# Sums of squares on four column groups, the norm's root and reciprocal on 136 columns, and another order for TensorE in the router's dispatch

**Trace summary.** One profiled execution on the slowest core, in us unless ns is written; L12 is line 12 of the kernel. 1 busy time (PEld: TensorE's weight loads), 2 busy tenths in 40 slices (PEclk: granted clock), 3 DMA queues, 4 the chain that ended last, 5 costly groups with the idle time before them and its releaser, 6 DMA issues. The chain is left out here.

```text
span 2533.2 us, 39454 instructions
## 1 busy us (share of the span) xinstructions
PE 2237.6 (88%) x16101; PEld 1190.0 (47%) x16101; DVE 765.4 (30%) x1724; ACT 469.9 (19%) x1026; POOL 215.7 (9%) x265
## 2 busy tenths in 40 slices
PE   6999599897999999999747989698899999999964
PEld 4874265595533333333235766478633333333333
DVE  3452367514211111111174312541511111111118
ACT  2120244303211111111103112100411111111100
POOL 0000100000111111111100000000011111111100
PEclk8999698898999999999978999889999999999987
DMA  7310576503899999999472310030599999999945
GB/s 259 111 45 23 184 267 217 200 1 130 328 412 404 399 421 390 381 413 400 189 282 68 67 50 17 0 100 10 233 360 393 407 400 420 378 397 393 391 171 230
DMA packets 163296, 629.63 MB, mean 249 GB/s; under 512 B 44928, under 2 KB 54944, under 8 KB 113452
## 3 DMA queue, kind: packets, MB, share of 16 engines
q1 hardware_dynamic: 133484, 548.81, 56.0%
q0 software_dynamic: 28384, 76.08, 7.7%
q10 hardware_dynamic: 1248, 2.23, 0.2%
HBM read 593.40 MB, written 62.87 MB: 259 GB/s over the span
## 5 line engine op out<-in xcount | busy, mean ns | idle before, releaser
L1455 PE MATMUL ps<-w,hgT 128*32 128x512 f32 x6016 | 674.1, 600 | 37.4 <-issue 31.2
L1455 PEld LDWEIGHTS ps<-w,hgT 128*32 128x32 f32 x6016 | 192.2, 111 | 448.1 <-issue 433.1
L1471 PE MATMUL ps<-w,hidT 128*32 128x512 f32 x3008 | 342.2, 595 | 2.9 <-DVE y L1585 1.9
L1578 DVE SCALAR_TENSOR_TENSOR hidq<-ps,gate,silu 128x256 f32<-128x256 f32 x94 | 45.5, 484 | 586.3 <-ACT silu L1544 577.7
L1544 ACT ACTIVATE silu<-ps 128x256 f32<-128x256 f32 x92 | 35.2, 383 | 823.3 <-PE ps L1455 823.3
L1471 PEld LDWEIGHTS ps<-w,hidT 128*32 128x32 f32 x3008 | 88.5, 109 | 187.1 <-issue 185.7
L1325 POOL DMA_INDIRECT hg<-h_rows,from_row x92 | 93.2, 1013 | 929.7 <-DVE gate L1573 876.5
L1585 DVE COPY y<-ps 128x512 f32<-128x512 f32 x92 | 63.6, 692 | 338.4 <-PE ps L1471 338.4
L416 PE MATMUL ps<-hT,ring 128*128 128x272 f32 x512 | 123.0, 399 | 10.0 <-DMA ring<-in_ab_w_in_dram 10.0
L1447 PEld LDWEIGHTS ps<-ident,hg 128*128 128x128 f32 x768 | 82.2, 141 | 82.3 <-issue 82.3
L1867 PE MATMUL ps<-hT,ring 128*128 128x272 f32 x512 | 120.6, 398 | 0.0
(11 more groups left out here) (360 smaller groups left out, 2339.8 us busy)
## 6 DMA issues: line engine op xcount, KB each, us to landing
w<-in_exp_w_dram SPq DMA_DIRECT2D x384, 1024.0 KB, 14.4
modw<-in_w_mod_dram SPq DMA_DIRECT2D x40, 1024.0 KB, 5.1
yt<-y_pairs SPq DMA_DIRECT2D x8, 4096.0 KB, 15.6
ring<-in_ab_w_in_dram SPq DMA_DIRECT2D x6, 2048.0 KB, 8.8
slab<-in_w_mod_dram SPq DMA_DIRECT2D x4, 2048.0 KB, 21.5
ring<-in_c_w_in_dram SPq DMA_DIRECT2D x4, 2048.0 KB, 11.9
w<-in_ab_w_out_dram SPq DMA_DIRECT2D x1, 4096.0 KB
h_rows<-htok SPq DMA_DIRECT2D x8, 512.0 KB, 3.4
```

Source lines behind the costliest of these rows:

```text
L1455: last = pe.matmul(flat(UP)[UNIT * j:UNIT * j + UNIT, :].rearrange("p (a n) -> p a n", a=2), hgT[:, k, UNIT * j:UNIT * j + UNIT], w13[slot ...
L1471: last = pe.matmul(flat(Y[half])[UNIT * j:UNIT * j + UNIT, :], hidT[:, k, UNIT * j:UNIT * j + UNIT], w2[slots[j]][:, k, half * 512:half * ...
```

**Timings so far.**

| what | value |
|---|---|
| median of 3 runs | 2542.26 us (2541.18 to 2553.86) |
| profiled execution, its span | 2534.9 us, 2533.2 us |
| PE, PEld busy | 2237.6 us (88%), 1190.0 us (47%) |
| DVE, ACT, POOL busy | 765.4 us (30%), 469.9 us (19%), 215.7 us (9%) |
| DMA, mean over the span | 249 GB/s |
| four reciprocals of the norms, 128x544 | 3.55 us each |
| dispatch in layer 1, products with `w3s` | 64 matmuls, 18.0 us |
| weight queue's waits for PE's second expert product, layer 1 | 408.5 us in 40 waits |

**Task.**

```python
hp = rms_norm(xp, norm_g[l, 0]) * (1.0 + mp[1]) + mp[0]     # before the mixer
xp = xp + mp[2] * mix_p                                    # mix = ... @ w_out
hp = rms_norm(xp, norm_g[l, 1]) * (1.0 + mp[4]) + mp[3]     # before the experts

def moe_tokens(h, rw, rb, w1, w3, w2, s1, s3, s2):
    s = jax.nn.sigmoid(h.astype(jnp.float32) @ rw.astype(jnp.float32))
    _, idx = lax.top_k(s + rb.astype(jnp.float32), TOP_K)
    g = jnp.take_along_axis(s, idx, axis=-1)
    g = g / jnp.sum(g, axis=-1, keepdims=True) * ROUTE_SCALE
    routed = moe_dispatch(h, idx, g, w1, w3, w2)            # sorts tokens by expert, 128 rows a block
    shared = (jax.nn.silu(h @ s1) * (h @ s3)) @ s2
    return (routed + shared).astype(h.dtype)
```

**Modification.**

`square_sum` makes its sum for four groups of 136 tokens, each on 32 partitions of PSUM, in place of two halves of 272 tokens on all 128. Root and reciprocal then act on 128x136. A new function `norm_pe` spreads the four groups' results to all partitions again, by matmuls with a column of the identity as weights, into PSUM, from where DVE reads them. In `dispatch` PE turns the selection before most of the shared expert's products, builds the tables with the second w1 pass between them, and makes both w3 passes at the end; the second hidden product gets a PSUM tile of its own. In `experts` PE waits for the last copies of the fixed blocks only ahead of the second product of an overflow block. Left out below are the new semaphore, the smaller tiles for root and reciprocal, and the calls of `norm_pe` ahead of the first projections of both layers.

```diff
@@ -96,6 +96,7 @@
 
 
 N_CONSTS = 14
+TQ = T // 4
 NSLAB = 12
 EARLY = 2
 CHUNKS = KT // 2
@@ -238,10 +239,11 @@
                 dve.wait_ge(vec, 1)
 
 
-def square_sum(g, pe, sq, k):
-
-    for t0, n, c0 in HALVES:
-        last = pe.matmul(g.ps[:, 0, c0:c0 + n], g.ones[:], sq[:, t0:t0 + n], start=(k == 0), stop=(k == KT - 1))
+def square_sum(g, pe, sq, k, last_k=KT - 1):
+
+    for q in range(4):
+        last = pe.matmul(g.ps[32 * q:32 * q + 32, 0, 0:TQ], g.ones[:, 0:32], sq[:, TQ * q:TQ * q + TQ],
+                         start=(k == 0), stop=(k == last_k))
     return last
 
 
...
@@ -307,15 +309,24 @@
 
     for k in range(0, KT, 2):
         pe.wait_ge(nm.pair_done, k // 2 + 1)
-        for t0, n, c0 in HALVES:
-            last = pe.matmul(g.ps[:, 0, c0:c0 + n], g.ones[:], g.hT[:, k, t0:t0 + n],
-                             start=(k == 0), stop=(k == KT - 2))
+        last = square_sum(g, pe, g.hT[:, k], k, KT - 2)
     last.then_inc(nm.ss_done, 1)
 
 
+def norm_pe(g, pe, nm):
+
+    pe.wait_ge(nm.rstd_done, 1)
+    for q in range(4):
+        for t0, t1 in ((TQ * q, min(TQ * q + TQ, TP)), (TP, T)):
+            if t0 >= TQ * q and t1 <= TQ * q + TQ:
+                last = pe.matmul(g.ps[:, 3, t0:t1], g.ident[:, 32 * q:32 * q + 1].to_broadcast([P, P]),
+                                 nm.rstd[:, t0 - TQ * q:t1 - TQ * q], start=True, stop=True)
+    last.then_inc(nm.spread, 1)
+
+
 def norm_act(g, act, nm):
 
-    act.activation(halves(nm.std), both(g.ps[:, 0]), ACT.Sqrt, bias=g.epsv[:], scale=1.0 / D).then_inc(nm.std_done, 1)
+    act.activation(nm.std, g.ps[:, 0, 0:TQ], ACT.Sqrt, bias=g.epsv[:], scale=1.0 / D).then_inc(nm.std_done, 1)
     for k in range(KT):
         act.wait_ge(nm.h_half, 2 * (k + 1))
         for t0, n, gr in GROUPS:
@@ -327,11 +338,11 @@
 
     dve.wait_ge(nm.std_done, 1)
     dve.reciprocal(nm.rstd, nm.std).then_inc(nm.rstd_done, 1)
-    dve.wait_ge(nm.rstd_done, 1)
+    dve.wait_ge(nm.spread, 1)
     for k in range(KT):
         for t0, n, gr in GROUPS:
             dve.scalar_tensor_tensor(out=g.hT[:, k, t0:t0 + n], in0=g.xT[:, k, t0:t0 + n],
-                                     scalar=g.scaleA[:, nm.l, nm.s, k, gr:gr + 1], in1=nm.rstd[:, t0:t0 + n],
+                                     scalar=g.scaleA[:, nm.l, nm.s, k, gr:gr + 1], in1=g.ps[:, 3, t0:t0 + n],
                                      op0=ALU.mult, op1=ALU.mult).then_inc(nm.h_half, 1)
 
 
@@ -347,7 +358,7 @@
         cktok = g.sb("cktok", [P, 4, 2, 512], c)
         raw, sq = g.sb("raw", [P, 2, T], c), g.sb("sq", [P, 2, T], c)
         std, rstd = g.sb("std", [P, 2, T], c), g.sb("rstd", [P, 2, T], c)
-        nm = Norm(g, 0, 0, std[:, 0], rstd[:, 0])
+        nm = Norm(g, 0, 0, std[:, 0, 0:TQ], rstd[:, 0, 0:TQ])
         raw_out, q_part = g.sem("raw_out"), g.sem("q_part")
         qkg, qkgs = a.qkg, g.sb("qkgs", [P, 4], c)
         oh, t5, rel, small_in = a.oh, a.t5, a.rel, a.small_in
...
@@ -1020,7 +1032,7 @@
 
             return g.ps[:, b // 2, (b % 2) * 512:(b % 2) * 512 + 512]
 
-        small = flat(6)
+        small = flat(1)
         N_IOTAS = 14
         with nc.Block() as block:
             @block.sync
@@ -1089,6 +1101,7 @@
                     if ks[-1] == KT - 1:
                         last.then_inc(done, 1)
 
+                norm_pe(g, pe, nm)
                 pe.wait_ge(w_in, 16)
                 for k in range(0, KT, 2):
                     pe.wait_ge(nm.h_done, 2 * k + 4)
@@ -1107,37 +1120,40 @@
                 for tt, (t0, n) in enumerate(TILES):
                     last = pe.matmul(flat(0)[0:n, tt * NE:(tt + 1) * NE], lgT[:, t0:t0 + n], fold[:], start=True, stop=True)
                 last.then_inc(lg_tok, 1)
-                for i in range(2, 10):
+                for i in range(2, 4):
                     turn_rows(i)
-                shared_up(0, w1, 2, up1, [3, 4, 5, 6, 7])
-                pe.wait_ge(sg, 2)
+                shared_up(0, w1, 2, up1, [3])
+                for i in range(4, 6):
+                    turn_rows(i)
+                shared_up(0, w1, 2, up1, [4])
                 pe.wait_ge(sel_done, 2)
                 for tt, (t0, n) in enumerate(TILES):
                     last = pe.transpose(g.ps[0:NE, 1, t0:t0 + n], sel[0:n, tt, :], g.ident[0:n, 0:n])
                 last.then_inc(mt_done, 1)
-                pe.wait_ge(g.w3_in, 16)
-                shared_up(0, w3, 0, up3, [0, 1])
+                shared_up(0, w1, 2, up1, [5, 6])
                 pe.wait_ge(key_done, 1)
                 pe.wait_ge(consts, N_IOTAS)
-                pe.wait_ge(ht_out, 10)
                 pe.matmul(small[0:NE, 0:NE], g.ones[0:NE, 0:NE], diag[:], start=True, stop=True).then_inc(kr_done, 1)
-                shared_up(0, w3, 0, up3, [2])
+                shared_up(0, w1, 2, up1, [7])
                 pe.wait_ge(place_done, 1)
                 pe.matmul(small[0:1, NE:2 * NE], eidx[:], place[:], start=True, stop=True).then_inc(be_done, 1)
-                shared_up(0, w3, 0, up3, [3])
+                for i in range(6, 8):
+                    turn_rows(i)
                 pe.wait_ge(blocks_done, 1)
                 pe.matmul(small[0:NE, 2 * NE:2 * NE + 1], before[:], blocks[:], start=True, stop=True)
                 pe.matmul(small[0:NE, 2 * NE + 1:2 * NE + 2], g.ones[0:NE, 0:NE], blocks[:], start=True, stop=True
                           ).then_inc(st_done, 1)
-                shared_up(0, w3, 0, up3, [4, 5])
+                for i in range(8, 10):
+                    turn_rows(i)
                 pe.wait_ge(code_done, 1)
+                pe.wait_ge(ht_out, 10)
                 for tt, (t0, n) in enumerate(TILES):
                     last = pe.transpose(flat(7)[0:n, tt * NE:(tt + 1) * NE], cum[:, t0:t0 + n], g.ident[0:NE, 0:NE])
                 last.then_inc(dt_done, 1)
-                shared_up(0, w3, 0, up3, [6, 7])
+                shared_up(1, w1, 1, up1, [0, 1, 2, 3, 4])
                 pe.wait_ge(own_done, 1)
                 pe.matmul(small[0:1, 0:NOV], eidx[:], owns[:], start=True, stop=True).then_inc(ov_done, 1)
-                shared_up(1, w1, 1, up1, range(KT))
+                pe.wait_ge(sil_done, 1)
                 for tt, (t0, n) in enumerate(TILES):
                     pe.wait_ge(pos_done, tt + 1)
                     pe.wait_ge(id_col, 8 * tt + 8)
@@ -1145,8 +1161,13 @@
                         last = pe.matmul(flat(5)[:, 0:NCOL], poshot[0:n, tt % 2, j, :], colhot[0:n, tt % 2, j, :],
                                          start=(tt == 0 and j == 0), stop=(tt == 4 and j == 7))
                     last.then_inc(tab_mm, 1)
-                pe.wait_ge(hid_done, 1)
-                shared_up(1, w3, 0, up3, range(KT))
+                    if tt < 3:
+                        shared_up(1, w1, 1, up1, [5 + tt])
+                pe.wait_ge(ov_tables, 2)
+                pe.wait_ge(g.w3_in, 16)
+                shared_up(0, w3, 0, up3, range(KT))
+                pe.wait_ge(tab_done, 1)
+                shared_up(1, w3, 2, up3, range(KT))
                 pe.wait_ge(g.w2_in, 16)
 
             @block.scalar
@@ -1283,9 +1304,6 @@
                 for tt in range(2, 5):
                     hot_columns(tt)
                     hot_places(tt)
-                dve.wait_ge(sil_done, 1)
-                dve.wait_ge(up3, 1)
-                dve.tensor_tensor(halves(hid[:, 0]), both(g.ps[:, 0]), halves(sil[:]), ALU.mult).then_inc(hid_done, 1)
                 dve.wait_ge(tab_mm, 5)
                 dve.tensor_copy(tab[:], flat(5)[:, 0:NCOL]).then_inc(tab_done, 1)
                 dve.wait_ge(tab_done, 1)
@@ -1294,9 +1312,12 @@
                 dve.tensor_copy(g.to_row[:], vals[:]).then_inc(rows_done, 1)
                 dve.wait_ge(rows_done, 1)
                 dve.tensor_scalar(g.from_row[:], g.to_row[:], PAIR_ROWS - 1, None, ALU.bitwise_and).then_inc(rows_done, 1)
+                dve.wait_ge(sil_done, 1)
+                dve.wait_ge(up3, 1)
+                dve.tensor_tensor(halves(hid[:, 0]), both(g.ps[:, 0]), halves(sil[:]), ALU.mult).then_inc(hid_done, 1)
                 dve.wait_ge(sil_done, 2)
                 dve.wait_ge(up3, 2)
-                dve.tensor_tensor(halves(hid[:, 1]), both(g.ps[:, 0]), halves(sil[:]), ALU.mult).then_inc(hid_done, 1)
+                dve.tensor_tensor(halves(hid[:, 1]), both(g.ps[:, 2]), halves(sil[:]), ALU.mult).then_inc(hid_done, 1)
                 dve.wait_ge(hid_done, 2)
                 dve.wait_ge(rows_done, 2)
                 dve.wait_ge(ov_tables, 2)
@@ -1510,8 +1531,6 @@
                     turn_hidden(turned_hid)
                 lower(NQ - 1)
                 m = more_blocks(pe)
-                pe.wait_ge(y_act, NQ)
-                pe.wait_ge(y_dve, NQ)
                 with pe.Fori(0, m) as o:
                     pe.wait_ge(x_in, 48 * o + 48)
                     pe.wait_ge(x_hgt, o + 1)
@@ -1519,6 +1538,8 @@
                     pe.wait_ge(x_hid, o + 1)
                     turn_hidden(x_turned_hid)
```

(10 more changed lines are left out.)

**Forecast.** TensorE was taken to bound the kernel where the change acts; 9 us for sums, 1 for norms, 10 for dispatch and 2 for overflow blocks made 22, so 2520 us from 2542, range 2509 to 2531.

**Effect.** The edit saved 0.7% of the run time.

The kernel became faster by 0.7%: the median of 20 runs fell from 2543.9 to 2526.01 us, and the ratio is 0.993 with a 95% interval of 0.9909 to 0.9952. Single runs scatter by more than that in both kernels (2533.43 to 2555.85 before, 2516.73 to 2548.1 after); where much of that comes from is shown at the end. The profiled execution took 2519.71 us, its span is 2518.0 us, 15.2 less than the one of before.

A forecast was written before the change was run, and what follows sets the result against it.

The forecast's parts named there:

- The dispatch term: Router's dispatch: the new order moves the block's end only by the idle time saved, about 5 us per layer, 10 in two.
- The sums' term: Output projections: a sum of squares takes 0.4 to 0.6 us instead of 1.08, saving about 0.55 us sixteen times, 9 us.
- The norms' term: Norms: shorter reciprocal and root, less spreading and handover, save 1.7 us each, but little reaches the end; 1 us in all.
- The overflow blocks: Experts: overflow blocks no longer wait for the copies before their first product (1.19 us), 2 us in two layers.
- the experts as shifted whole: Experts: fed by weights that wait for TensorE's buffers, so an earlier start shifts them whole; no separate size given.

**Why the prediction was right.**

The forecast was 2520 us from 2542, 22 us less by 9 for the sums, 1 for the norms, 10 for dispatch and 2 for the overflow blocks. The kernel went from 2543.9 to 2526.01 us, 17.9 less (ratio 0.993, 0.9909 to 0.9952). The forecast was right in direction and size, and the stretches that the change touches lost 23.0 us between the two profiles. But the terms within it were off both ways, dispatch too small by 7 us and the projections' sums too large by 5, so that the sum came out this near is in part luck.

**Main cause: TensorE waits less, and its products take less time, in the router's dispatch.** Dispatch, from the norm's root to the first expert's turned rows, went from 77.14 to 67.09 us in layer 0 and from 74.97 to 68.07 in layer 1, 16.9 of the 23.0 us. With the new order alone, on the old norms, it took 70.06 and 68.62 us, so the order by itself takes out 13.4 us. The waits that went are TensorE's for copies of turned rows (3.9 us in layer 0, 2.7 in layer 1) and for the step that tells which expert owns which overflow block (3.37 us in both, then 0.62 and none): the turnings now have products between them, and most of the second w1 pass stands ahead of that step. The early part of the order is needed for this. With the selection turned late again, behind the first w1 pass and all turned rows, no products between the first steps of the chain and all else as changed, dispatch took 73.60 and 74.33 us, and four of those steps held TensorE for 7.16 us in layer 0 where they hold it for 2.06 in the changed kernel. Whether the early start or the products between the steps count for more was not taken apart.

**The dispatch term, 5 us a layer, was named too small.** It took the block's end to move by the idle time saved and by nothing else. The idle time was right: from the first turned rows to the last shared product it fell by 5.1 us in layer 0 and by 4.8 in layer 1 (8.08 to 3.29). But busy time fell as well with the same matmuls, by 4.1 and 2.7 us, and that the forecast put at nothing. In layer 1 of the kernel before the first w3 pass was cut in pieces between the steps and took 8.67 us, and the second, in one run, 9.29; both in one run at the end take 14.93. Part of that is the clock: the second pass took its 9.29 us for 32 matmuls, with a granted clock of 0.86 over its stretch, 1831.0 to 1843.5, and 1.00 in the eleven microseconds ahead. In the changed kernel the stretch of the two passes in layer 1 has 1.00 throughout:

```profile
1831.00:1843.50 12.50, 11.20 (x48) 8.96 (x48) 1.83 (x6) 0.64 (x2) 2.12 (x2) 0.86 0.28 88
```

```profile
1810.40:1825.50 15.10, 15.00 (x66) 12.08 (x64) 1.83 (x6) 0.62 (x1) 2.13 (x2) 1.00 0.57 232
```

That part is not all a gain. The first expert product now takes 8.59 us in layer 0 and 8.71 in layer 1, where it took 7.07 in both, and the granted clock from 1825.5 to 1838.0 is 0.86: the stretch at half clock stands behind the block's end here and gives back 1.5 us a layer. With the order alone it stood inside dispatch (7.72 us for the 4.85 of five w1 slices in layer 0, 16.62 us for the two w3 passes in layer 1), and the first expert product took 7.07 us.

**The sums' term, 9 us in sixteen sums, was named twice too large for the projections.** The two output projections became 2.1 us shorter each. The forecast counted the matmuls, 0.4 to 0.6 us for 1.08, and took the rest of a slice as unchanged. The matmuls did fall to 0.44 us, but the period of a slice only from 8.58 to 8.35. With every sum made twice the period is 8.59: the second sum costs 0.24 us. So the sum's own work is 0.24 us. The old period held 36 matmuls of one form, 0.238 us each, so the 32 products take 7.63 us of the new one; 8.35 less 7.63 and 0.24 leaves 0.48 us, paid once for each visit to the weights of 32 columns; that it is the change of form and back is what fits, not what a run shows alone. The last sum of a projection, which stands behind a wait, went from 1.18 to 0.44 us, but the wait grew from 0.90 to 1.45.

**A place was missed.** The setup makes eight sums of the same kind back to back, and there the column groups pay in full: PE's timeline of the setup, before and after.

```profile
26.56 7.60 PE L244 MATMUL ps<-xsq,ones 128*128 128x272 f32 x32
34.09 3.66 PE L251 MATMUL ps<-slab,sc 128*32 128x256 f32 x64
```

```profile
24.84 2.06 PE L245 MATMUL ps<-xsq,ones 128*32 128x136 f32 x64
27.15 1.93 PE L253 MATMUL ps<-slab,sc 128*32 128x256 f32 x32 [0.24 <-DMA slab<-in_w_mod_dram]
32.89 2.97 PE L253 MATMUL ps<-slab,sc 128*32 128x256 f32 x32 [3.81 <-DMA slab<-in_w_mod_dram]
```

They fell from 7.60 to 2.06 us, but 3.81 us of it are given back at once to a weight slab that had not landed; 1.9 us reach the first norm. (Its root stands at 38.84 to 39.98 us in the four kernels profiled with the new sums, and at 41.79 and 41.91 in the two with the old.) The Trainium skill, in "TensorE: Matmul & The Clock Gate", Part 3 (Packing small matmuls), says that matmuls on different column tiles run at the same time in the array, and shows 2.38 times the speed for three of them. The trace agrees for sums that follow each other, 3.7 times for four (7.60 by 2.06); for sums set singly between full products it is 8.58 by 8.35 a slice.

**The norms' term, 1 us in all, held.** The reciprocal fell by 2.55 us, as forecast, but the spreading took 2.42 us in layer 0's dispatch and 1.87 in layer 1's, where the forecast had 1.3 with the handover: its ten matmul instructions come behind a wait, and the granted clock of these stretches is 0.57 and 0.67. From the root to the first router product that left 0.4 us in layer 0 (7.19 to 6.76) and 1.0 in layer 1 (7.19 to 6.22). In layer 1 it is lost again at once: the load of the shared expert's weights then holds TensorE for 1.11 us (0.81 before), and from the first router product to the turning of the logits it takes 11.59 us where it took 9.96, at a granted clock of 0.76 where it was 0.86. Ahead of the two mixers nothing was left, since TensorE waits there for a weight ring and for the gates' bias, before and after. **The overflow blocks** gave 0.75 us a layer for the 1 in the forecast, because TensorE still waits 0.44 us there, now for ACT's copy of the turned rows.

**What stays open.** The changed stretches lost 23.0 us in the profiles, and the medians 17.9, with an interval from 12 to 23. The forecast took the experts as shifted whole; they took 4.7 and 0.9 us longer in the changed kernel's profile, and of that the first product's clock explains 3. The denser dispatch is not what makes them longer in layer 0: with the order alone they took 590.5 us there, as before (590.2), and in the four kernels with the new sums 592.7 to 594.9, the one with the old dispatch among them (593.2); these four are also those whose first product there ran slow. In layer 1 all six lie between 594.6 and 597.4. These are single profiles, and why layer 0 differs is open. Nor do the times share out the gain: the order alone gave 0.9937 and the sums and norms alone 0.9942, where the whole change gave 0.993. With the sums and norms alone, dispatch behind the router also became 2.9 and 2.3 us shorter (58.93 to 56.07 and 57.81 to 55.56 from the turning of the logits on). In layer 0 TensorE's wait for turned rows is 0.94 us there and was 3.09, because a store of earlier rows lands sooner; why it does was not tried. The new order removes that wait by itself, so the two halves save it only once together.

**What to carry to other kernels.**

Where a chain of small steps alternates between two engines, start it as early as its input allows and put the bulky products between its steps; products that nothing waits for go last, in one piece. Here the second paid only with the first: with the late start dispatch stayed at 73.60 and 74.33 us, though the w3 passes stood at the end. Count the idle time of the bounding engine in the stretch to price it, and then look what runs at a lower clock behind the gaps. Small matmuls on column groups pay when several follow each other; a single one between full products loses much of its gain (0.23 us a slice were left of 0.64), so gather them where the order allows; only the setup's eight in a row show that here.

**What the runs showed of the hardware.**

Much of the scatter of single runs lies in a stage that no kernel here changes. Layer 0's attention makes the same 2012 matmuls in all of them, and its length goes with the granted clock. The same stage in the changed kernel with the selection turned late, in the kernel before, and in the changed one with every sum made twice (window, length, busy PE, PEld, DVE, ACT, POOL, granted clock, DMA share, GB/s):

```profile
283.00:482.00 199.00, 180.91 (x2012) 108.53 (x2012) 124.97 (x356) 82.11 (x244) 0.73 (x1) 0.90 0.66 233
```

```profile
288.00:492.00 204.00, 185.35 (x2012) 110.86 (x2012) 125.78 (x359) 82.31 (x244) 0.73 (x1) 0.87 0.64 227
```

```profile
284.00:513.00 229.00, 210.73 (x2012) 123.13 (x2012) 126.37 (x359) 82.17 (x244) 0.73 (x1) 0.76 0.58 202
```

DVE and ACT are busy for the same time in each, within about 1%; PE is busy 180.91 us at a mean clock of 0.90 and 210.73 at 0.76. The mean is a mixture of full clock and half of it: the traces' clock records hold no other value. So the stage took up to 30 us more or less in these profiles, more than the whole change, and in the changed kernel's 20 runs the four fastest (2516.73 to 2518.09 us) had a mean granted clock of 0.930 or 0.931 and the two slowest (2545.4 and 2548.1) one of 0.919. Why the clock differs from run to run no run here shows. A change of 18 us is therefore read from the stretches that it touches, not from a few times of the whole.
